# First projection group before the norm: load order, deferred norm factor and VectorE sums at the start of a hybrid decoder step

**Profiler page.** One profiled execution on the slowest core, in us unless ns is written; L12 is line 12 of the kernel. 1 busy time (PEld: TensorE's weight loads), 2 busy tenths in 40 slices (PEclk: granted clock), 3 DMA queues, 4 the chain that ended last, 5 costly groups with the idle time before them and its releaser, 6 DMA issues.

```text
span 679.2 us, 8889 instructions
## 1 busy us (share of the span) xinstructions
PE 613.9 (90%) x3431; PEld 406.5 (60%) x3431; DVE 291.8 (43%) x938; ACT 177.5 (26%) x426; POOL 80.8 (12%) x101
## 2 busy tenths in 40 slices
PE   3899999999999699799999789999898987799995
PEld 1688888788577578688877433333332332334684
DVE  0349529767557899844311550010000101016563
ACT  2322425730535132444300411111110110100323
POOL 5000012321011111101000121121111111100000
PEclk9899799999999799799999889999897997989998
DMA  8933334999314657626899678999999999997001
GB/s 215 310 124 125 124 132 136 350 323 360 133 39 152 216 160 234 198 63 199 361 371 423 257 260 333 427 424 424 419 426 420 424 422 420 424 411 273 1 1 64
DMA packets 45268, 179.62 MB, mean 264 GB/s; under 512 B 3883, under 2 KB 12527, under 8 KB 36896
## 3 DMA queue, kind: packets, MB, share of 16 engines
q1 hardware_dynamic: 34704, 147.21, 55.7%
q0 software_dynamic: 10000, 30.67, 14.3%
q10 hardware_dynamic: 520, 1.15, 0.5%
HBM read 167.65 MB, written 17.39 MB: 272 GB/s over the span
## 4 chain that ended last, share of the span: by engine, by line
PE 62%; DMA 21%; DVE 11%; issue 2%; ACT 2%; ACTq 1%; SPq 0%; DVEq 0%
PE bank L896 20%; DMA arena<-in_w_exp_up 15%; PE bank L1332 11%; PE bank L1127 8%; DVE arena L1786 6%; PE bank L1368 5%; DMA arena<-in_w_in 4%; PE bank L1466 4%; DVE arena L1794 2%; PE bank L1041 2%; DVE arena L2026 1%; DMA arena<-in_lb_logits 1%; PE bank L1341 1%; PE bank L985 1%; PE bank L920 1%
## 5 line engine op out<-in xcount | busy, mean ns | idle before, releaser
L896 PE MATMUL bank<-hT,arena 128*128 128x264 f32 x832 | 194.0, 394 | 4.5 <-DMA arena<-in_w_in 4.5
L896 PEld LDWEIGHTS bank<-hT,arena 128*128 128x128 f32 x832 | 159.4, 194 | 34.3 <-DMA arena<-in_w_in 3.5
L1332 PE MATMUL bank<-arena,hT 128*64 128x512 f32 x512 | 124.9, 644 | 20.2 <-DMA arena<-in_w_exp_up 14.9
L1332 PEld LDWEIGHTS bank<-arena,hT 128*64 128x64 f32 x512 | 41.3, 148 | 95.2 <-issue 92.9
L1794 DVE SCALAR_TENSOR_TENSOR hT<-hT,sq,bank 128x256 f32<-128x256 f32 x16 | 7.7, 481 | 143.4 <-ACT hT L1708 143.4
L1786 DVE TENSOR_TENSOR arena<-arena 128x256 f32<-128x256 f32 (+7 forms) x146 | 60.5, 460 | 14.4 <-ACT arena L1601 8.0
L1368 PE MATMUL bank<-arena,sq 128*64 128x512 f32 x256 | 58.5, 598 | 0.9 <-ACT sq L1713 0.9
L1127 PE MATMUL bank<-arena 128*128 128x264 f32 x256 | 58.1, 387 | 1.4 <-issue 1.4
L1127 PEld LDWEIGHTS bank<-arena 128*128 128x128 f32 x256 | 48.3, 190 | 10.5 <-issue 2.4
L1533 ACT ACTIVATE arena<-bank 128x264 f32<-128x264 f32 x44 | 17.0, 389 | 120.8 <-PE bank L896 120.8
L1708 ACT ACTIVATE hT<-bank 128x256 f32<-128x256 f32 x16 | 6.1, 384 | 147.8 <-PE bank L1332 147.8
(11 more groups left out here) (302 smaller groups left out, 647.0 us busy)
## 6 DMA issues: line engine op xcount, KB each, us to landing
arena<-in_w_exp_gate SPq DMA_DIRECT2D x16, 2048.0 KB, 25.8
arena<-in_w_exp_up SPq DMA_DIRECT2D x16, 2048.0 KB, 30.1
arena<-in_w_exp_down SPq DMA_DIRECT2D x16, 2048.0 KB, 21.1
arena<-in_w_in SPq DMA_DIRECT2D x13, 2048.0 KB, 9.3
out<-arena POOLq DMA_DIRECT2D x18, 512.0 KB, 5.0
arena<-in_w_out SPq DMA_DIRECT2D x4, 2048.0 KB, 11.4
arena<-in_state_ssm POOLq DMA_DIRECT2D x8, 512.0 KB, 8.1
arena<-in_state_hgrn POOLq DMA_DIRECT2D x8, 512.0 KB, 4.8
```

The source lines that it names most:

```text
L896: last = mm(ps[:, 0:T], w[:, k, j * P:(j + 1) * P], hT[:, k], start=(k == 0), stop=(k == KT - 1))
L1332: last = mm(bank[p][r, :].rearrange("p (w f) -> p w f", w=2), xgT[:, p, k % 4, CAP * (k // 4):CAP * (k // 4) + CAP], gu[:, :, k, FF // 2 * ...
```

**Timings so far.**

| what | value |
| --- | --- |
| time, median of 3 runs | 677.31 us (668.75 to 677.89) |
| the profiled execution's own time | 681.0 us |
| its span | 679.2 us |
| mean granted TensorE clock | 0.955 |
| PE busy | 613.9 us (90%) |
| DVE busy | 291.8 us (43%) |
| ACT busy | 177.5 us (26%) |
| chain that ended last | PE 62%, DMA 21%, DVE 11% |
| DMA moved | 179.62 MB, mean 264 GB/s |

**Computes.**

```python
def rmsnorm(x, w):
    return (x * lax.rsqrt(jnp.mean(x * x, axis=-1, keepdims=True) + EPS)) * w

h = rmsnorm(x, norm_mix_w)                 # 1024 features
proj = h @ w_in                            # 1024 x 6672 columns
z, xbc, dt_raw, q, f_raw, v, g = jnp.split(proj, offs, axis=-1)
xbc, conv_new = causal_dwconv(xbc, conv_buf, conv_w, conv_b)   # 1536 channels
xbc = jax.nn.silu(xbc)
...
x = x + mix
x = x + hier_moe(rmsnorm(x, norm_ffn_w), ...)
x = x + sigmoid(rmsnorm(x, norm_ple_w) @ w_ple_gate) * (p @ w_ple_proj)
y = rmsnorm(x, final_norm_w)
```

**Modification.** The first load brings only the identity, causal and ones columns of the constants; the rest follows after the first weight group. The first weight group no longer waits for the parameters. norm_mix_w has a load and a small transpose of its own. The first four projection tiles multiply RAW = xT * norm_mix_w, and VectorE multiplies each by the norm factor when it takes it out of PSUM. The squares are summed over the 8 feature tiles on VectorE, so one ones matmul is left, issued after the second projection tile. The SSM state loads on GpSimd's queue wait for the first weight group. hT is made from RAW for the later groups.

```diff
@@ sync
-            eng.dma_start(K[:, :], consts[:, 0:K_N]).then_inc(ld_k, 16)
+            eng.dma_start(K[:, 0:K_AFTER], consts[:, 0:K_AFTER]).then_inc(ld_k, 16)
...
-            eng.wait_ge(ld_prm, 16 * 9)
             for g, c in enumerate(starts):
+                if g == 1:
+                    eng.dma_start(K[:, K_AFTER:K_N], consts[:, K_AFTER:K_N]).then_inc(ld_kr, 16)
+                    eng.wait_ge(ld_prm, 16 * 8)
                 if g >= 2:
@@ gpsimd
+            eng.wait_ge(w_slot[0], 16)
             for b in range(4):
                 s1_load(b)
@@ tensor
             eng.wait_ge(ld_k, 16)
+            eng.wait_ge(ld_mix, 16)
+            nc.tensor.transpose(open_v("mixw")[:, 0:KT], mrow[0:KT], ident[0:KT, 0:KT]).then_inc(v_full, 1)
...
-            eng.wait_ge(ld_prm, 16 * 9)
-            nc.tensor.transpose(open_v("prm")[:, 0:R_N], prow[0:R_N], ident[0:R_N, 0:R_N]).then_inc(v_full, 1)
-            for ft in range(KT):
-                norm_part(0, ft)
...
                 for k in range(KT):
-                    if very_first:
+                    if group == 0 and j == 0:
+                        eng.wait_ge(raw_ready, k + 1)
+                    if group == 1 and j == 0:
                         eng.wait_ge(norm_done, k + 1)
-                    last = mm(ps[:, 0:T], w[:, k, j * P:(j + 1) * P], hT[:, k], start=(k == 0), stop=(k == KT - 1))
+                    x = RAW[:, k] if group == 0 else hT[:, k]
+                    last = mm(ps[:, 0:T], w[:, k, j * P:(j + 1) * P], x, start=(k == 0), stop=(k == KT - 1))
...
+                    if g == 0 and j == 0:
+                        eng.wait_ge(ld_prm, 16 * 8)
+                        nc.tensor.transpose(open_v("prm")[:, 0:R_N], prow[0:R_N], ident[0:R_N, 0:R_N]).then_inc(v_full, 1)
+                    if g == 0 and j == 1:
+                        ps = open_v("norm", 0)
+                        eng.wait_ge(first_sum, KT - 1)
+                        mm(ps[:, 0:T], ones, sq[:, 0], start=True, stop=True).then_inc(v_full, 1)
@@ scalar
+            eng.dma_start(mrow[0:KT], ins["norm_mix_w"][0].rearrange("(c p) -> c p", p=P)).then_inc(ld_mix, 16)
...
+            eng.wait_ge(table_in, 1)
+            activation(chips[:, 1:2], chips[:, 1:2], ACT.Sqrt)
...
-            eng.wait_ge(ld_k, 16)
             for ft in range(KT):
-                ps = full("xT", ft)[:, 0:T]
-                activation(sq[:, ft], ps, ACT.Square).then_inc(sq_done, 1)
-                activation(xT[:, ft], ps, ACT.Copy).then_inc(a_took, 1)
-            root(0)
+                activation(xT[:, ft], full("xT", ft)[:, 0:T], ACT.Copy).then_inc(a_took, 1)
+            for ft in range(KT):
+                square(ft, a_took, ft + 1)
+            eng.wait_ge(ld_kr, 16)
+            eng.wait_ge(v_full, jv["norm", 0] + 1)
+            eng.wait_ge(v_took, jv["prm"] + 1)
+            activation(rstd[:, 1], bank[4 + jv["norm", 0] % 4][:, 0:T], ACT.Sqrt, scale=1.0 / D, bias=eps).then_inc(v_took, 1)
...
             for n in range(CT):
-                proj(n)
+                if n >= 4:
+                    eng.wait_ge(a_took, ja["proj", 3] + 1)
+                    proj(n)
@@ vector
+            nc.vector.memset(chips[:, 1:2], 1.0).then_inc(table_in, 1)
+            nc.vector.tensor_copy(mixw, full("mixw")[:, 0:KT]).then_inc(v_took, 1)
+            took("mixw")
+            for ft in range(KT):
+                eng.wait_ge(a_took, ja["xT", ft] + 1)
+                ts(RAW[:, ft], xT[:, ft], mixw[:, ft:ft + 1], ALU.mult).then_inc(raw_ready, 1)
+            for ft in range(1, KT):
+                eng.wait_ge(sq_done, ft + 1)
+                if ft > 1:
+                    eng.wait_ge(first_sum, ft - 1)
+                tt(sq[:, 0], sq[:, 0], sq[:, ft], ALU.add).then_inc(first_sum, 1)
             nc.vector.tensor_copy(prm[:, 0:R_N], full("prm")[:, 0:R_N]).then_inc(v_took, 1)
             took("prm")
-            norm(0, R_MIX)
+            took("norm", 0)
+            link(nc.vector.reciprocal(rstd[:, 0], rstd[:, 1]))
+
+            def first_take(n):
+                eng.wait_ge(a_full, ja["proj", n] + 1)
+                tt(PR[:, n], bank[ja["proj", n] % 4][:, 0:T], rstd[:, 0]).then_inc(a_took, 1)
+
+            def normalised(ft):
+                tt(hT[:, ft], RAW[:, ft], rstd[:, 0]).then_inc(norm_done, 1)
+
+            for n in range(2):
+                first_take(n)
+                for ft in range(4 * n, 4 * n + 4):
+                    normalised(ft)
+            for n in range(2, 4):
+                first_take(n)
+            eng.wait_ge(ld_kr, 16)
             eng.wait_ge(ld_p, 32)
```

More of the change, by code:

```diff
@@ L77 @@
 ZEROS = 528
-R_CW, R_CB, R_SN, R_HN, R_MIX, R_FFN, R_PLE, R_FIN, R_LB = 0, 48, 60, 68, 76, 84, 92, 100, 108
-R_N = 124
+R_CW, R_CB, R_SN, R_HN, R_FFN, R_PLE, R_FIN, R_LB = 0, 48, 60, 68, 76, 84, 92, 100
+R_N = 116
 def constants():
@@ L153, in make_jobs @@
         a.add("xT", ft)
-    a.add("norm", 0)
+    v.add("mixw")
     v.add("prm")
+    v.add("norm", 0)
     v.add("prmD")
@@ L309, in build @@
         crow = carve(CONV)
+        mrow = carve(P)
         convu = carve(CT, NS, 3)
@@ L342, in build @@
         KK = sq
+        RAW = PR[:, P_Z:P_Z + KT]
         ysq, osq, ms = PR[:, P_Z:P_Z + 8], PR[:, P_V:P_V + 8], PR[:, P_Q:P_Q + 8]
@@ L416, in small @@
                                **{c: s for c, s in zip(names, shape)})
+        mixw = small(KT)
         wdt = small(KT, H)
@@ L458, in build @@
         v_full, v_took = sem("v_full"), sem("v_took")
-        ld_k = sem("ld_k")
+        ld_k, ld_kr, ld_mix = sem("ld_k"), sem("ld_kr"), sem("ld_mix")
+        table_in, raw_ready, first_sum = sem("table_in"), sem("raw_ready"), sem("first_sum")
         ld_x = [sem(f"ld_x{i}") for i in range(3)]
@@ L510, in build @@
         o_store = sem("o_store")
-        SUM_BANK = [bank[i] for i in (0, 2, 3, 4)]
+        SUM_BANK = [bank[i] for i in (4, 0, 2, 3)]
         block = ctx.enter_context(nc.Block())
@@ L854, in open_v @@
                 return bank[4 + n % 4]
[L856 to L862, removed]
             def norm_sum(k, x):
@@ L883, in _, with proj_tile @@
                 last.then_inc(a_full, 1)
-            eng.wait_ge(ld_prm, 16 * 9)
-            nc.tensor.transpose(open_v("prm")[:, 0:R_N], prow[0:R_N], ident[0:R_N, 0:R_N]).then_inc(v_full, 1)
-            for ft in range(KT):
-                norm_part(0, ft)
-            def proj_tile(slot, j, first, n_bank, very_first=False):
+            def proj_tile(slot, j, first, n_bank, group=None):
                 w = W[:, slot].rearrange("p (k c) -> p k c", k=KT)
@@ L902, in proj_group @@
                     n = ja["proj", 4 * g]
-                    proj_tile(g % 2, j, n, n, g == 0 and j == 0)
+                    proj_tile(g % 2, j, n, n, g)
+                    if g == 0 and j == 0:
[5 more added lines that the diff above has]
+                        mm(ps[:, 0:T], ones, sq[:, 0], start=True, stop=True).then_inc(v_full, 1)
             proj_group(0)
@@ L1498, in full @@
                 return bank[n % 4]
+            eng.dma_start(mrow[0:KT], ins["norm_mix_w"][0].rearrange("(c p) -> c p", p=P)).then_inc(ld_mix, 16)
             for r, name, rows in ((R_CW, "conv_w", 48), (R_CB, "conv_b", 12), (R_SN, "ssd_norm_w", 8),
-                                  (R_HN, "hg_norm_w", 8), (R_MIX, "norm_mix_w", 8), (R_FFN, "norm_ffn_w", 8),
+                                  (R_HN, "hg_norm_w", 8), (R_FFN, "norm_ffn_w", 8),
                                   (R_PLE, "norm_ple_w", 8)):
```

**Effect.** Faster: a run takes 1.1% less time than it did.

The kernel after takes 667.3 us, the median of 20 runs, against 676.92 us for the kernel before (20 runs). The ratio is 0.9889 with a 95% interval of 0.9866 to 0.9911: 1.1% faster, which is within 2%, or 7.5 us (6.0 to 9.1) of 676.92. That ratio leaves disturbed runs out and the medians do not, which is why their difference, 9.6 us, is larger.

A forecast was written before the change was run, and what follows sets the result against it. A load and the norm were taken to bound the start, then PE. The first projection 9.3 us sooner, less 1.1 us for two pieces between tiles, gave 8.2 us and 669 us, range 660 to 677.

The forecast's parts named there:

- 8.2 were forecast: Whole kernel: net gain in us, 9.3 from the earlier first projection less 1.1 for two pieces between its tiles.
- With an early load alone little would be gained: Kernel start: weights land at 26.01 but hT's first tile is ready only near 25.9, so the norm must move too.
- Weights near 16, first projection near 16.7, 9.3 us sooner.: Kernel start: weights follow x in the same queue, land near 16, and the first projection starts 9.3 us sooner.
- 380 GB/s: Loads at the start: estimated rate of the early slices, used for x's second tile and the 2.1 MB of weights.
- my own terms, 9.7 and 5.5: Loads at the start: x's second tile lands near 9.7, 1.9 us sooner; the weights need 5.5 us more.
- not 16.2: Transposes of x at the start: 6.5 us long, forecast to end near 16.2.
- 1.1 us back through the two pieces between the tiles.: First projection tiles: PE meets the parameter transpose (0.47) and one ones matmul pair (about 0.6), taken off 9.3.
- The prediction had left that open: First projection tiles: they ran at a granted clock of 0.90, which could go either way.
- From there the chain is PE, and the shift stays: From the second weight group, due near 34: PE sets the time, and later stages move along with the earlier start.
- they were forecast near 29: Second group's weights: sharing 4.9 MB with constants and state loads, about 14 us at 350 GB/s, they land near 29.
- The rival, less granted clock and 682 us: Whole kernel: PE without early idle gets 0.02 less clock, costing about 13 us, time 682; slower by over 2%: 0.02.

**Why the prediction was right.**

The prediction was 669 us, in a range of 660 to 677, with a change of less than 2% at 0.81. Measured were 667.3 us and a ratio of 0.9889 (0.9866 to 0.9911), which is 7.5 us where 8.2 were forecast. The direction, the size and the reason held; single terms were off and made up for each other, which was luck.

**The main cause.** The first projection waited for two things that ended together: the weights landed at 26.01, and hT's first tile was ready near 25.9. Taking either away alone gained next to nothing at the second weight group, whose start in the kernel before is 43.17. With the loads alone moved (constants split, weights sent early, state loads held back) it started at 43.11 and 43.05 in two forms (times 0.9951 and 1.0001 of the kernel before, the latter with an interval of 0.9962 to 1.0040). With the norm alone moved off the way (factor applied behind the matmul, squares summed on VectorE) it started at 46.07, and the time was 1.0017 (0.9981 to 1.0054) of the kernel before. With both it started at 35.34, which is 7.8 us sooner, and the time fell by 7.5 us.

**"With an early load alone little would be gained" was right.** The trace of the kernel with the loads alone moved has no weight load in its chain of the first 43 us; the norm brought the first projection to 25.50 in one form (the rest of the constants behind the weights) and 27.65 in the other (ahead of them). That both second groups then started as in the kernel before is in part chance: the four tiles took 16.69 us in the first form, with the granted clock at 0.50 for a while, and 14.48 in the second, with 1.00. The first form also held a table load of 1.28 us in its chain, so about 2 us from the loads alone stay possible, not more than a part of the 7.8. One of its two forms timed 0.9951 (0.9916 to 0.9985), and neither its start nor anything else I found explains that half per cent; it stays open.

**Weights near 16, first projection near 16.7, 9.3 us sooner.** Measured 17.06, 17.11 and 8.94 us. I used one rate, 380 GB/s, for both x and weights; with it my own terms, 9.7 and 5.5, give 15.2 and not 16, and the constants taken from ahead of x were 0.79 MB, not 0.7. The kernel before moved only 202 GB/s from 8 to 10 us and 91 from 10 to 12, so x had more to gain there than that rate allows: 3.29 us instead of 1.9. Its second tile came at 8.36 and not 9.7, and the transposes ended at 14.96 and not 16.2. The weights came later, since between 8 and 12 us only 182 to 225 GB/s were moved. This is the term that was mis-sized, and small loads on GpSimd's queue were its cause: with 0.27 MB of them sent after the weights, 382 and 390 GB/s were moved in the same stretch, and the weights had landed by 14.06. The Trainium skill, page DMA: Bandwidth & Descriptors, section Queues, rings and completion order, says that a DMA engine takes turns between the queues it has work for, a packet at a time; the trace agrees as far as it goes, since weights on SyncE's queue landed 3.0 us later for loads on GpSimd's. The same page of the Trainium skill, section Specifications, puts the smallest size for full rate at 512 bytes; of the 266 KB moved away, 144 KB were in runs of 16 to 64 bytes, but no run here varied the size.

**1.1 us back through the two pieces between the tiles.** The start gained 8.94 us and the second group 7.83, so 1.11 us came back, the forecast sum by another path. The two pieces cost 0.55 us in the chain, not 1.1, and the four tiles with them took 16.59 us against 16.20. The other 0.72 us lie after the group: the step to the second group took 1.64 us (33.70 to 35.34) against 0.92 before, because a copy on VectorE that TensorE waits for now stands behind the last eviction. Inside the tiles two slow starts cancel: the first sixteen matmuls took 1.78 us more than later ones (5.35 against 3.57), and the kernel before lost 1.72 us to a lower granted clock (16.20 us for the four tiles, against 14.48 at 1.00 in the second form of the loads alone). The prediction had left that open.

**"From there the chain is PE, and the shift stays" was right.** The difference is 7.83 us at the second group and 8.97 at 190 us. The weights of the second group were no wait: they were forecast near 29, and from 30 to 32 us the DMA engines were busy for 0.03 of the time. The later growth to 16.3 us in the pair of traces is not the change: with the norm alone moved, the second group started 2.9 us after the kernel before's, and still the last expert that waits for weights started at 591.79 against 594.78. The two stretches looked at in that growth are equal matmuls at other clocks: 32 of them took 8.73 us at a granted clock of 0.81 and 9.84 at 0.72 in the kernel before, and 7.09 at 1.00 in the kernel after.

**The rival, less granted clock and 682 us, did not come.** In the 20 runs of the kernel after the mean granted clock was between 0.955 and 0.974; in 23 runs of the kernel before on one of the chips of the experiments it was between 0.954 and 0.973. Nor is a higher clock the main gain: with the norm alone moved the median clock of 12 runs was 0.9695, against 0.964 in those 23, and the kernel was no faster. A share of a microsecond or two is not excluded, since its second group started 2.9 us later and its time rose by only 1.2 (1.3 less to 3.7 more).

**What to carry to other kernels.**

Where two independent paths end at the same instruction within a fraction of a microsecond, changing one can be worth next to nothing, and a test of each half alone reads as a failure; cost both paths to their ends before judging either. A factor per token can be moved behind a matmul, and its whole chain of sum, root and reciprocal then runs beneath it. When the first large load starts the kernel, count the small loads of every queue as its rivals: here 0.27 MB of them held it back by 3.0 us, and the first matmul by 2.3.

**What the runs showed of the hardware.**

- The first sixteen projection matmuls after the transposes took 5.35 us in the kernel after, where sixteen take 3.57 us later, although the granted clock read 1.00 throughout. With all constants in one load ahead of x they took 6.27 us, with the norm alone moved 6.03, with the small loads sent after the weights 5.08. In the kernel before, where TensorE had been idle for 3.10 us, the row from 28 to 30 us reads 0.50 (1.2 GHz) instead. Both that row and the one from 18 to 20 us of the kernel after, at 1.00, hold six matmuls, where later rows of 2 us hold eleven. So the granted clock did not show every slow start; what slowed those at 1.00 is not shown.
- The table load of the root costs 1.28 us only where nothing hides it. The Trainium skill, page ScalarE: Activation LUTs, section What ACT_TABLE_LOAD costs, adds a drain of about 1.38 us to the load at each switch to another set of tables. In the kernel with the loads alone moved the load ran from 21.14 to 22.42 and the root started at 22.43, so no drain showed behind it; by the measurement, 1.28 us is the cost there.
- The same weight load, issued at 12.54 and 12.61 us behind the same queue, took 13.47 us in the kernel before and 14.51 us in the one with the norm alone moved, in one trace each. A difference of a microsecond between two single traces of a load is weak evidence of a change.
